# Layer 0's start: modulation split between TensorE and VectorE, first two tiles run chunk by chunk

## The edit

Of layer 0's modulation, TensorE computes the shift alone (16 matmuls). The scale weights come transposed, 128 output columns on the partitions, and VectorE multiplies each of the 8 blocks by each of the two conditioning rows and sums (16 operations of 1024 columns, with `accum_out`). The conditioning rows are spread over the partitions by matmuls with a row of ones. Tiles 0 and 1 get a buffer of their own, `ramp_raw`, and are scaled, shifted, split and multiplied chunk by chunk, in turn, for chunks 0 to 5, then chunks 6 and 7 of each. The small numbers of lambda and the decays are no longer made ahead of pass 0 but behind tiles 3 to 7 of it, and their loads are issued last. The diff, cut to its core:

```diff
-ADA_SLOTS = 7
+ADA_SLOTS = 4
+RAMP = 2
+LAM_TILES = (3, 4, 5, 6, 7)
...
-        ada = sb("ada", [P, ADA_SLOTS, 2 * D], at=setup_bufs)
+        ada = sb("ada", [P, ADA_SLOTS, D], at=setup_bufs)
+        adaT = sb("adaT", [P, ADA_SLOTS, D], at=setup_bufs)
+        cond_row = sb("cond_row", [P, 2, D], at=setup_bufs)
+        mod_prod = sb("mod_prod", [P, D], at=setup_bufs)
+        mod_rows = sb("mod_rows", [P, D], at=setup_bufs)
+        ramp_raw = sb("ramp_raw", [P, RAMP, KC, P], at=setup_bufs)
...
+        cond_flat = ramp_raw.rearrange("p t k n -> p t (k n)")[0:1, :, :]
+
+        def cond_ps(st):
+
+            return tp_ps[st].rearrange("p b n -> p (b n)")
...
         def sp_setup(e):
 
-            e.dma_start(cond[:, :, :], A["cond"]).then_inc(s_const, 16)
-            e.dma_start(ident[:, :], A["ident"]).then_inc(s_const, 16)
-            e.dma_start(npre[:, :, :], A["npre"]).then_inc(s_const, 16)
-            e.dma_start(adab[:, :, :], A["adab_cols"]).then_inc(s_const, 16)
-            sp_load(e, 0, 0, 0, 0, True)
+            e.dma_start(cond[:, :, :], A["cond"]).then_inc(s_c_in, 16)
+            e.dma_start(cond_flat, A["cond_rows"].unsqueeze(0)).then_inc(s_c_in, 16)
             for k in range(KC):
+                slot = k % ADA_SLOTS
                 if k >= ADA_SLOTS:
-                    e.wait_ge(s_ada_used, k - ADA_SLOTS + 1)
-                e.dma_start(ada[:, k % ADA_SLOTS, :], A["ada_w0"][k * P:(k + 1) * P, :])\
-                    .then_inc(s_ada[k % ADA_SLOTS], 16)
-                if k == 0:
-                    e.dma_start(own_rows[:, :], A["own_rows"]).then_inc(s_more, 16)
-                    e.dma_start(lam_in[:, :, :], row_broadcast(A["diff_lambda"][0])).then_inc(s_more, 16)
-                    e.dma_start(log_e[:, :, :], row_broadcast(A["ret_decay_logit"][0])).then_inc(s_more, 16)
-                    e.dma_start(dec_cols[:, :], A["dec_cols"]).then_inc(s_more, 16)
-                    e.dma_start(subln[:, 0, :], row_broadcast(A["diff_subln"][0])).then_inc(s_more, 16)
-                    e.dma_start(npost[:, :, :], A["npost_cols"]).then_inc(s_more, 16)
-            sp_load(e, 0, 1, 0, 1, True)
-            for k in range(KC):
-                if k == KC - 1:
+                    e.wait_ge(s_sc_used, 2 * (k - ADA_SLOTS + 1))
+                e.dma_start(adaT[:, slot, :], A["ada_scaleT"][k]).then_inc(s_sc_in[slot], 16)
+                if k >= ADA_SLOTS:
+                    e.wait_ge(s_shift, k - ADA_SLOTS + 1)
+                e.dma_start(ada[:, slot, :], A["ada_shift"][k]).then_inc(s_sh_in[slot], 16)
+                if k == 1:
+                    e.dma_start(ident[:, :], A["ident"]).then_inc(s_const, 16)
+                    e.dma_start(npre[:, :, :], A["npre"]).then_inc(s_const, 16)
+                    e.dma_start(adab[:, :, :], A["adab_cols"]).then_inc(s_const, 16)
+                if k in (2, 3):
+                    sp_load(e, 0, k - 2, 0, k - 2, True)
+            for c in range(KC):
+                if c == KC - 1:
                     e.wait_ge(*weights_done(0, 0))
-                e.dma_start(w_first[k], weight_chunk(0, k)).then_inc(s_w_first[k], 16)
+                e.dma_start(w_first[c], weight_chunk(0, c)).then_inc(s_w_first[c], 16)
+                if c == 3:
+                    sp_load(e, 0, 2, 1, 0, False)
+            e.dma_start(own_rows[:, :], A["own_rows"]).then_inc(s_more, 16)
+            e.dma_start(lam_in[:, :, :], row_broadcast(A["diff_lambda"][0])).then_inc(s_more, 16)
+            e.dma_start(log_e[:, :, :], row_broadcast(A["ret_decay_logit"][0])).then_inc(s_more, 16)
+            e.dma_start(dec_cols[:, :], A["dec_cols"]).then_inc(s_more, 16)
+            e.dma_start(subln[:, 0, :], row_broadcast(A["diff_subln"][0])).then_inc(s_more, 16)
+            e.dma_start(npost[:, :, :], A["npost_cols"]).then_inc(s_more, 16)
 
         def act_setup(e):
 
-            def split_first(chunks):
-
-                for c in chunks:
-                    e.wait_ge(s_w_first[c], 16)
-                    e.activation(whi[0][:, c, :], w_first[c], ACT.Copy).then_inc(s_w_hi, 1)
-
-            e.wait_ge(s_const, 16 * N_FIRST)
+            e.wait_ge(s_c_in, 32)
             e.activation(cond_silu[:, :, :], cond[:, :, :], ACT.Silu).then_inc(s_sete, 1)
-            act_square(e, 0, 0, 0)
-            act_norm(e, 0, 0, 0)
-            e.wait_ge(s_set, 9)
-            e.activation(lam_exp[:, :], lam_sum[:, :], ACT.Exp).then_inc(s_sete, 1)
-            e.activation(log_g[:, :, :], log_e[:, :, :], ACT.Exp).then_inc(s_sete, 1)
-            e.wait_ge(s_set, 14)
-            e.activation(c_dec[:, :, :], log_g[:, :, :], ACT.Exp, scale=float(P))
-            e.activation(k_dec[:, :, :], k_arg[:, :, :], ACT.Exp).then_inc(s_sete, 1)
-            e.wait_ge(s_ada_used, KC)
-            e.activation(mod_rows[:, 0:D], mod_ps[:, 0:D], ACT.Copy).then_inc(s_mod_rows, 1)
-            act_square(e, 0, 0, 1)
-            split_first(range(1))
-            act_hi(e, 0, 0, 0, 0)
-            act_norm(e, 0, 1, 1)
-            split_first(range(1, KC))
-            act_square(e, 0, 1, 0)
+            for st in range(2):
+                e.wait_ge(s_cond_ps, st + 1)
+                e.activation(cond_row[:, st, :], cond_ps(st), ACT.Silu).then_inc(s_sete, 1)
+            for t in range(RAMP):
+                act_square(e, 0, 0, t)
+                act_norm(e, 0, t, t)
+            e.wait_ge(s_shift, KC)
+            e.activation(mod_rows[0:2, :], mod_ps, ACT.Copy).then_inc(s_sete, 1)
+            for c in range(KC):
+                e.wait_ge(s_w_first[c], 16)
+                e.activation(whi[0][:, c, :], w_first[c], ACT.Copy).then_inc(s_w_hi, 1)
+                if c == KC - 1:
+                    act_norm(e, 0, 2, 0)
+                for t in range(RAMP):
+                    e.wait_ge(s_r_raw, RAMP * c + t + 1)
+                    e.activation(a_hi[t][:, c, :], ramp_raw[:, t, c, :], ACT.Copy).then_inc(s_r_hi, 1)
+                if c == 5:
+                    act_square(e, 0, 1, 0)
+
+        def act_lam(e, L):
+
+            if L == LAM_TILES[1]:
+                e.wait_ge(s_set, 12)
+                e.activation(lam_exp[:, :], lam_sum[:, :], ACT.Exp).then_inc(s_sete, 1)
+                e.activation(log_g[:, :, :], log_e[:, :, :], ACT.Exp).then_inc(s_sete, 1)
+            if L == LAM_TILES[3]:
+                e.wait_ge(s_set, 17)
+                e.activation(c_dec[:, :, :], log_g[:, :, :], ACT.Exp, scale=float(P))
+                e.activation(k_dec[:, :, :], k_arg[:, :, :], ACT.Exp).then_inc(s_sete, 1)
+
+        def pe_ramp_xT(e, t):
+
+            e.wait_ge(s_xn, t + 1)
+            for c in range(KC):
+                last = e.transpose(ramp_xT(t, c), x_n[:, c * P:(c + 1) * P], ident[:, :])
+            last.then_inc(s_xT, 1)
+
+        def ramp_xT(t, c):
+
+            return tp_ps[t].rearrange("p b (k n) -> p (b k) n", n=P)[:, c, :]
+
+        def pe_ramp_mm(e, t, c):
+
+            e.wait_ge(s_r_lo, RAMP * c + t + 1)
+            e.wait_ge(*weights_done(0, c))
+            for a, w in ((a_hi[t], whi[0]), (a_hi[t], wlo[0]), (a_lo[t], whi[0])):
+                for b in range(2):
+                    mm = e.matmul(y_ps[t][:, b, :], a[:, c, :], w[:, c, b * HB:(b + 1) * HB],
+                                  start=(c == 0 and a is a_hi[t] and w is whi[0]),
+                                  stop=(c == KC - 1 and a is a_lo[t]))
+            if c == KC - 1:
+                mm.then_inc(s_mm, 1)
 
         def pe_setup(e):
 
+            e.wait_ge(s_set, 3)
+            e.wait_ge(s_c_in, 32)
+            for st in range(2):
+                for b in range(2):
+                    mm = e.matmul(tp_ps[st][:, b, :], ones[0:1, :], cond_flat[:, st, b * HB:(b + 1) * HB],
+                                  start=True, stop=True)
+                mm.then_inc(s_cond_ps, 1)
             e.wait_ge(s_sete, 1)
             for k in range(KC):
-                if k == KC // 2:
-                    pe_xT(e, 0, 0)
-                e.wait_ge(s_ada[k % ADA_SLOTS], 16 * (k // ADA_SLOTS + 1))
-                for b in range(4):
+                e.wait_ge(s_sh_in[k % ADA_SLOTS], 16 * (k // ADA_SLOTS + 1))
+                for b in range(2):
                     mm = e.matmul(ps[0:2, b, :], cond_silu[:, k, :], ada[:, k % ADA_SLOTS, b * HB:(b + 1) * HB],
                                   start=(k == 0), stop=(k == KC - 1))
-                mm.then_inc(s_ada_used, 1)
-            e.wait_ge(s_mod_rows, 2)
-            for b in range(2 * KC):
-                t = e.transpose(mod_cols[:, b, :], mod_rows[:, b * P:(b + 1) * P], ident[0:2, 0:2])
-            t.then_inc(s_mod_cols, 1)
-
-        def dve_setup(e):
-
-            n = 0
+                mm.then_inc(s_shift, 1)
+                if k == KC - 2:
+                    e.wait_ge(s_const, 16 * N_FIRST)
+                    pe_ramp_xT(e, 0)
+            pe_ramp_xT(e, 1)
+            e.wait_ge(s_sete, 4)
+            for k in range(KC):
```

(183 more changed lines are left out.)

## The program it belongs to

```python
mod = jax.nn.silu(c) @ ada_w[l] + ada_b[l]
shift, scale, gate = jnp.split(mod[:, None, :], 3, axis=-1)
mod_c = jax.nn.silu(c_ctx) @ ada_w[l] + ada_b[l]
shift_c, scale_c, gate_c = jnp.split(mod_c, 3, axis=-1)
h = rmsnorm(x, norm_pre[l]) * (1.0 + scale) + shift
hc = rmsnorm(xc, norm_pre[l]) * (1.0 + scale_c) + shift_c
# even_mixer: split(h @ w_in), retention, pooling; odd_mixer: differential attention with
lam = jnp.exp(jnp.sum(lp[0] * lp[1])) - jnp.exp(jnp.sum(lp[2] * lp[3])) + lam_init
```

## The kernel as it stood

| what | value |
|---|---|
| time, median of three runs | 1780.7 us (1774.52 to 1927.1) |
| time of the profiled execution | 1788.9 us |
| span of its slowest core (core 1) | 1787.1 us |
| PE busy over the span | 1715.7 us (96%) |
| DVE, ACT, POOL busy | 867.1, 549.1, 539.8 us |
| 0 to 10 us: PE busy | 0.00 us |
| 30 to 40 us: PE busy, granted clock, DMA | 10.00 us, 1.00, 331 GB/s |
| 50 to 60 us: PE busy, granted clock, DMA | 6.99 us, 0.71, 170 GB/s |
| 60 to 70 us: PE busy, granted clock | 8.80 us, 0.81 |
| 110 to 150 us: PE busy, granted clock | 40.00 us, 0.81 |
| 250 to 300 us: PE busy, granted clock | 50.00 us, 1.00 |

### Profiler output for the unedited kernel

The page is one execution under the profiler, slowest core; times in us unless marked ns, Lnnn a source line. Parts: engine busy times, 40 slices in busy tenths (PEclk is TensorE's granted clock), DMA queues, the critical chain, the costliest instruction groups (busy, mean ns, idle before and its releaser), DMA issues.

```text
span 1787.1 us, 22143 instructions; the slowest of 8 cores (1754.1 to 1787.1 us)
## 1 busy us (share of the span) xinstructions
PE 1715.7 (96%) x8681; PEld 1435.9 (80%) x8681; DVE 867.1 (49%) x1300; ACT 549.1 (31%) x843; POOL 539.8 (30%) x471
## 2 busy tenths in 40 slices
PE   7899999999999999889999999999999999889997
PEld 1688888888788887888888888888888888778886
DVE  0644453666523322678722225565642222469982
ACT  1432232111224111223322223434321111268872
POOL 0432332111111212233234443333321111147863
PEclk9788899999999999999999999999999999989999
DMA  8444455666565666889655554666654444766631
GB/s 272 143 146 157 139 165 173 221 221 216 166 193 165 181 181 185 243 232 246 205 186 166 165 179 143 194 195 193 178 179 122 124 124 130 211 221 236 224 126 47
DMA packets 174935, 321.43 MB, mean 180 GB/s; under 512 B 13168, under 2 KB 95216, under 8 KB 173808
## 3 DMA queue, kind: packets, MB, share of 16 engines
q1 hardware_dynamic: 174256, 317.92, 57.4%
q0 software_dynamic: 576, 2.10, 0.4%
HBM read 214.59 MB, written 105.38 MB: 179 GB/s over the span
## 4 chain that ended last, share of the span: by engine, by line
PE 84%; DVE 5%; DMA 5%; ACT 2%; issue 2%; SPq 1%; POOL 1%; DVEq 0%; ACTq 0%; POOLq 0%
PE ps L1411 68%; DMA vg_in<-vg 3%; PE ps L2035 2%; PE ps L1386 2%; PE ps L2048 2%; PE ps L2036 2%; PE ps L2007 1%; PE ps L578 1%; DVE amax L2147 1%; PE ps L1396 1%; ACT prob L2114 1%; PE ps L817 1%; PE ps L1776 1%; PE ps L1788 1%; PE ps L1790 1%
## 5 line engine op out<-in xcount | busy, mean ns | idle before, releaser
L1411 PE MATMUL ps<-whi,a_hi 128*128 128x512 f32 x1824 | 578.3, 399 | 9.1 <-DVE a_lo L1267 7.4
L1411 PE MATMUL ps<-wlo,a_hi 128*128 128x512 f32 x1824 | 569.9, 394 | 0.0
L1411 PE MATMUL ps<-whi,a_lo 128*128 128x512 f32 x1824 | 569.7, 394 | 0.0
L1411 PEld LDWEIGHTS ps<-wlo,a_hi 128*128 128x128 f32 x1824 | 348.3, 191 | 72.9
L1411 PEld LDWEIGHTS ps<-whi,a_lo 128*128 128x128 f32 x1824 | 348.4, 191 | 72.8
L1411 PEld LDWEIGHTS ps<-whi,a_hi 128*128 128x128 f32 x1824 | 342.0, 191 | 78.8 <-DVE a_lo L1267 5.8
L1167 ACT ACTIVATE a_hi<-a_raw 128x1024 fp32r<-128x1024 f32 x114 | 120.4, 1056 | 435.1 <-DVE a_raw L1260 251.8
L1056 POOL TENSOR_TENSOR wlo<-w_raw,whi 128x1024 fp32r<-128x1024 f32 x48 | 118.0, 2458 | 348.1 <-ACT whi L1063 348.0
L1267 DVE TENSOR_TENSOR a_lo<-a_raw,a_hi 128x1024 fp32r<-128x1024 f32 x114 | 164.6, 1444 | 89.1 <-ACT a_hi L1167 89.0
L1296 DVE COPY y_out<-ps 128x512 f32<-128x512 f32 (+1 forms) x54 | 46.9, 869 | 297.2 <-ACT y_out L1180 160.0
L1083 POOL TENSOR_TENSOR y_out<-t_cos,t_sin 128x1024 f32<-128x1024 f32 x38 | 93.9, 2471 | 251.6 <-DVE t_sin L1288 251.6
(11 more groups left out here) (183 smaller groups left out, 1858.4 us busy)
## 6 DMA issues: line engine op xcount, KB each, us to landing
a_raw<-hT SPq DMA_DIRECT2D x54, 512.0 KB, 5.9
x_in_s<-in_x_all SPq DMA_DIRECT2D x36, 512.0 KB, 6.4
hT<-a_raw SPq DMA_DIRECT2D x36, 512.0 KB, 3.4
k_st<-kT SPq DMA_DIRECT2D x16, 1152.0 KB, 10.4
w_raw<-in_od_w_in SPq DMA_DIRECT2D x32, 512.0 KB, 6.3
w_raw<-in_ev_w_in SPq DMA_DIRECT2D x20, 512.0 KB, 6.6
qk<-y_out SPq DMA_DIRECT2D x18, 512.0 KB, 4.4
vg<-y_out SPq DMA_DIRECT2D x18, 512.0 KB, 3.0
```

Source lines behind the costliest of these rows:

```text
L1411: mm = e.matmul(y_ps[j][:, b, :], a[:, k, :], w[:, k, b * HB:(b + 1) * HB], start=(k == 0 and a is a_hi[j] and w is hi), stop=(k == KC - 1 ...
```

## Timing with the edit

Run time went down by 1.0%.

| | before | after |
|---|---|---|
| time, median of 4 runs | 1778.16 us | 1760.14 us (1758.47 to 1789.27) |
| ratio after to before, 95% interval | | 0.9899 [0.9865, 0.9933] |
| time of the profiled execution | 1788.9 us | 1759.0 us |
| span of its slowest core | 1787.1 us | 1757.0 us |
| first product of tile 0 starts, on that core | 52.75 us | 41.30 us |

The gain is 18 us in this first measurement, 1.0%. Medians take in every execution; the ratios leave out those in which one die ran over 1% longer than the other at a lower clock, or which took over 1.5% more than the kernel's fastest.

A forecast was written before the change was run, and what follows sets the result against it. TensorE, busy for 96% of the span, was taken as the bound, so only an earlier start counts: tile 2 at about 67 us instead of 83, -16 us on 1780.7 us, gives about 1764 us, range 1751 to 1778 us.

The forecast's parts named there:

- the start of tile 2: In pass 0's start-up: the first product of tile 2 comes at about 67 us instead of 83.
- the last eight groups of float32 matmuls take 13.84 us: In the modulation before the change: TensorE's last eight float32 matmul groups take 13.84 us and end at 44.5 us.
- A modulation bounded by DMA and VectorE, ready at about 37 us: At the head: 9 MB at 331 GB/s land at about 33 us, VectorE keeps up, scaling starts at about 37 us.
- A first product at about 39 us: Tile 0: the first product needs one chunk, not a whole tile, and starts some 14 us earlier, at about 39 us.
- 28 us for the two tiles, at a clock of 0.81: Tiles 0 and 1: 96 matmuls take 25 us, transposes 1 us, waits for splits 2 us.
- All later work follows unchanged, -16 us: From tile 2 on: TensorE is the limit, so the earlier start reaches the end whole, -16 us on 1780.7 us.
- The lambda numbers fall into idle time: Behind tiles 3 to 7: the moved lambda numbers fall into VectorE's idle time; no separate gain or cost was given.
- The low clock, which in the profile lasts from 50 to over 200 us, could shift by 5 us either way: TensorE's low clock from 50 to over 200 us: it could shift by some 5 us either way.
- The strongest counter-case, handshakes that bound the ramp at over 5 us a chunk: Tiles 0 and 1: scale, split and weight-split handshakes exceed 5 us a chunk, tile 2 starts at 83 us, time 1781 us.

## Afterwards

### Why the prediction was right on the whole, and which of its steps missed

The prediction was 1764 us in a range of 1751 to 1778; the first measurement was 1760.14 us. The main cause is the one that it gave: TensorE's main work starts earlier. With the change the start of tile 2 moved from 82.94 to 66.98 us on the slowest cores of the two profiled executions (67 was forecast), and on cores at full clock the last transposes of pass 0, those of tile 17, came at 236.0 us instead of 249.7. Cores with a mean clock of 0.98 or more had a span of 1753.5 us against 1765.7 in the same series, so 12 of the 13.7 us reach the end. The forecast was 16 us and the first medians differed by 18; that the two are so near is partly luck, as the low clock below shows.

Where the 13.7 us come from was shown by undoing one part at a time. With the whole modulation back on TensorE, the transposes came 5.4 us later; with tiles 0 and 1 as whole tiles again, 4.0 us later; with only the six small loads (own rows, lambda, decays, subln, npost) back near the head, 5.1 us later. The three add up to 14.5 us, but they are not independent: the late loads alone, in the kernel before, brought 1.7 us, which is within the spread of the cores.

- *Before, the last eight groups of float32 matmuls take 13.84 us*: misread. Its 32 records are 16 matmuls, two records each, and so the last four of eight groups; the other four stand ahead of it. The end at 44.5 us was read rightly, and no term rests on the count.
- *A modulation bounded by DMA and VectorE, ready at about 37 us*: right in kind, 2 us short. Scaling started at 39.18 us. The sum had DMA ending at about 33 us and 4 us of tail. The tail held: on core 0 the last shift weights landed at 35.0 us and scaling started at 39.02. The landing was 2 us late. From 25 us on the loads of pass 0's weights were issued behind the last modulation weights, which landed at 35.2 us on core 5, and that core had moved 10.0 MB by 35 us, 0.6 MB more than the modulation weights and the rows; at 331 GB/s that is 1.7 us, an estimate. That these loads are the cause is not shown.
- *A first product at about 39 us*: 41.30 us, for the same reason.
- *28 us for the two tiles, at a clock of 0.81*: 25.7 us. On core 5 the clock was 0.67 from 41 to 46 us and 0.98 to 1.00 behind it; 96 matmuls at the 2.75 us that twelve of them take at 1.00 would be 22 us. The wait ahead of tile 2 was 1.09 us, where 2 us had been added. These misses and the late start cancelled, and so tile 2's start was hit to 0.02 us; that is luck, not precision.
- *All later work follows unchanged, -16 us*: not quite. Tile 3's `x_n` came late, because GpSimd added tile 0's rope halves for 3.31 us before it could compute `rstd`, and TensorE waited 1.28 us. On core 5 tile 2's start moved by 16.3 us (83.32 to 66.98), but tile 3's transposes by 14.8 (86.05 to 71.26).
- *The lambda numbers fall into idle time*: true; from tile 3's transposes to tile 17's it took 164.8 us on core 5 before and 164.9 after. But this looked only at VectorE. What the move is worth lies in their loads. Issued ahead of seven of the eight blocks of modulation weights, in the changed kernel, they left the DMA engines at 2 to 47 GB/s from 7.5 to 11 us on core 0. The prediction named no term for it.
- *The low clock, which in the profile lasts from 50 to over 200 us, could shift by 5 us either way*: the step that failed. It was read from the slowest core alone. Only cores 0 and 1 had it; the other six were at 1.00 from 70 or 80 us to the end of pass 0. In a second trace of the same kernel no core had it early, and cores 2 and 3 had one at 747 to 908 us. A pair that has one loses some 20 us, not 5: in a later trace of the changed kernel such cores reached tile 17's transposes at 255.1 to 257.5 us, the others at 235.1 to 237.5. In three series the changed kernel had 1 such pair in 4 executions, 12 in 12 and 11 in 12 (counted by a mean clock of 0.955 to 0.974), and its ratio was 0.9899, 0.9991 and 0.9927; the kernel before had 7 in 25, 6 in 19 and 24 in 29 in the three series of the experiments. The first ratio held no such pair among the executions it compared on the side of the changed kernel, so its 18 us are the start-up gain and some luck.

The granted clock of the low stretches is 0.81. The Trainium skill, "TensorE: Matmul & The Clock Gate", Part 1, tells of a peak-current limiter that takes a whole die to 13/16 (0.8125) of the clock when three or more of its cores run dense matmuls, and holds it there while the load lasts. The level agrees with the trace. The reach does not: here all eight cores multiplied at once, and in the traces pairs of cores fell for about 160 us and came back to 1.00 under the same load, while the rest of their die was at 1.00 for most of that time. By that rule of the Trainium skill the six other cores would have run at 0.81 too; the measurement decides.

The strongest counter-case, handshakes that bound the ramp at over 5 us a chunk, did not come: TensorE had its 72 matmuls of chunks 0 to 5 in one piece of 18.27 us, 3.0 us a chunk, because two tiles share each split weight chunk. With the matmuls of tile 0 ahead of tile 1's, it waited up to 0.94 us ahead of a chunk and tile 17's transposes came 2.8 us later.

Left open: whether the ramp without gaps, in which TensorE goes through six chunks of both tiles without a wait, brings such low pairs. On one chip the kernel with all of tile 0's matmuls ahead of tile 1's had 4 in 12 executions and the changed kernel 11 in 12, which speaks for it; the kernel before had 24 in 29 there, which speaks against it. With that ramp kept and the modulation back on TensorE there were 3 in 10, with that ramp kept and the small loads near the head 11 in 11, in two different series. No run controlled when or where a stretch comes.

### What to carry to other kernels

At the head of a kernel, the order in which loads are issued is a cost of its own: six small loads ahead of most of the large ones cost 5.1 us here once DMA bounded the start, and 1.7 us, within the spread of the cores, while TensorE did. Where work is paced by a shared resource that is being prepared chunk by chunk, give each chunk two consumers. Before a stretch at a low clock enters a sum, look at it on all cores and in a second trace, and judge a gain of 1% by a point in the trace as well as by the slowest core.

### What the runs showed of the hardware

The granted clock fell to 0.50 after TensorE had stood still for a few microseconds, and it shows in the ramp: with the modulation back on TensorE core 0 was at 0.50 from 45 to 50 us, behind some 4 us with only small transposes. The Trainium skill, "TensorE: Matmul & The Clock Gate", Part 1, gives half the clock, 1.2 GHz, for an idle array; the trace agrees with 0.50.

Neighbouring cores fall to 0.81 together: cores 0 and 1, and 4 and 5, in both later traces of the changed kernel, from about 45 to 205 us and from about 76 to 235 us. The stretches of the other traces are as long: 763 to 923 us on cores 0 and 1 with tile 0's matmuls ahead of tile 1's, 747 to 908 us on cores 2 and 3 of the kernel before. Twelve matmuls of 512 columns take 3.15 us there and 2.75 us at 1.00.
